# A hybrid decoder layer on eight cores: group norm's end, w_in by column blocks, a new order of the pieces

## The chip, the cores and the metric

The kernel runs on the 8 cores of one Trainium2 chip, each with a sequence and 16 decode tokens of its own. Nothing passes between the cores. The metric is device microseconds of the slowest core, and the median of several runs is compared. Engines are named as in the profile: TensorE (PE), VectorE (DVE), ScalarE (ACT), GpSimd (POOL) and SyncE (SP), which issues all the transfers.

## The reference, cut to what matters

A decoder layer (D = 1024, T = 2048 prompt positions per core, 16 decode tokens per core):

```
h    = rmsnorm(x) * g1
proj = h @ w_in                       # 512 pool columns, then 1792: r k v (512 each), zw za (64 each), zg (128)
pool = windowed means of proj[:, :512] minus the token, @ pool_w, * pool_scale
ps   = p + (previous p - p) * mu      # token shift of the 1792 columns
# 8 heads x 64: decay from tanh(zw), a from za, gate g from sigmoid(zg); kk normalised per head
S    = S * decay + (S @ -kk) (x) (kk * a) + v (x) k ;   y = S @ r
y    = ((y - mean) * rsqrt(var + eps)) * ln_x_g + ln_x_b       # group norm, per head
y    = (y + (sum(r * k * r_k)) * v) * g                         # bonus, gate
x    = x + concat(pool, y) @ w_out
x    = x + square(relu(rmsnorm(x) * g2 @ w_up)) @ w_down
out  = rmsnorm(x) * gf
```

The decode tokens do the same with states given to them. Outputs are both results and the new states.

## The kernel before, in words

The prompt is worked on in 16 tiles of 128 positions. The front works on super-tiles of two tiles (256 positions), of which there are 8. The work is cut into named pieces, each with its part on every engine:

- Front of a super-tile: `norm` (two tiles: ScalarE normalises xin into hnb, TensorE transposes, VectorE copies to hT), `u` (pool projection) with `band` and `mixp` (pool means and map), 14 `ts` (128 columns of the shifted projection each: 0 and 1 are zw/za and zg, then r, k, v of each of four head pairs hp), `lora` (tanh, sigmoid), 4 `sig` (decay and a), and per head pair `kk` (norm of k), `cum` (cumulated decay) and `pre` (operands of the recurrence).
- Local part of a tile: `tr` (transposes), `amat` (chunk matrices, masked by VectorE), `neu` levels 0 to 5 (a triangular inverse by doubling; ScalarE empties UW and LW, VectorE QB).
- Recurrence, two chunks of 64: `x`, `sa`, `m`.
- Group norm and output of a tile: `gbn` (bonus into Cb), `gsq`, `gvar` (T1 = y times rsqrt), `gfin` (gate matmul on TensorE, and on VectorE for each hp T1 = T1 * ln_x_g + Cb, then mixT = (T1 + ln_x_b) * gate: eight operations of 128 columns), `out` (matmuls with w_out, residual into xo, stored to x1).
- Decode tokens: `s_...` pieces, and `wo` (w_out rows cast), `w0` (the first MLP weights through one staging buffer), `xl`, `h2`, `up`.

Every engine runs the pieces in an order of its own. A piece gets a place on a time line of slots (one per tile) from `spread`; a number from SHIFT is added, and one from LATER for that engine; `in_order` sorts by the sum. Pieces of one kind keep their own sequence. SyncE goes through TensorE's order and issues transfers where a piece has some, waiting there for what frees the buffer. The waits between engines are counts on semaphores, so each engine stands in order behind its own.

The start: `sync_program` loads w_in in eight chunks of 128 rows (stgw, three buffers), and VectorE scales each by norm1_g into WIN ahead of all its pieces. `u` 0 and `s_tok` 0 wait for the eighth ("wi7"); the pieces of super-tile 0 come after `s_tok`.

The MLP (MORDER, the same for all engines) takes d_ff in four blocks fb of 1024. For each it runs `up` (8 of 128 columns, over groups of four tiles; group 1 is the decode tokens), evicted by ScalarE's relu into rl (two buffers) and squared by VectorE into actT, and `dn` (two halves per tile, VectorE adds into X1). In block 0 the `h2` pieces of the next group (ScalarE's copy into xb16, TensorE's transposes, VectorE's copy into H2T) are woven between the ups. VectorE waits ahead of MORDER for the prompt's state stores (wkv_p).

Of the kernel before, what the change touches and what calls it, by code (L numbers as in the profile page):

```python
# [175 lines left out]
def build_program():  # L176
# [18 lines left out]
    with es:  # L195
# [38 lines left out]
        WOUT = M.alloc("WOUT", [128, 8, D], BF16)  # L234
        POOLW = M.alloc("POOLW", [128, 4, 128], BF16)
# [37 lines left out]
        BK = [M.alloc(f"BK{i}", [128, 2, 8, 64], BF16) for i in range(2)]; VT = [M.alloc(f"VT{i}", [128, 8, VW], BF16) for i in range(2)]  # L273
        UB = [M.alloc(f"UB{i}", [128, 2, 8, CH], BF16) for i in range(2)]; KA = [M.alloc(f"KA{i}", [128, 2, 8, CH], BF16) for i in range(2)]
# [45 lines left out]
        H2Ts = M.alloc("H2Ts", [128, 8, NS], BF16); actTs = M.alloc("actTs", [128, 8, NS], BF16); accS = M.alloc("accS", [128, 8, NS], F32)  # L320
# [27 lines left out]
        DVE_LOAD = steps("dve_load", [f"pd{i}" for i in range(3)] + ["wi0", "wi1", "wi2", "poolw", "l12a", "l12b", "glo"] + [f"rko{hp}" for hp in range(4)] + [f"wi{c}" for c in range(3, 8)])  # L348
# [47 lines left out]
        PE_GATE = steps("pe_gate", ["g"]); DVE_FIN = steps("dve_fin", [f"{k}{hp}" for hp in range(4) for k in "sg"])  # L396
# [5 lines left out]
        PE_UP = steps("pe_up", ["p"]); ACT_UP = steps("act_up", ["rl"]); DVE_UP = steps("dve_up", ["sq"])  # L402
        PE_DN = steps("pe_dn", ["p"]); DVE_DN = steps("dve_dn", ["x"])
# [4 lines left out]
        def front(st):  # L408
            out = [(("norm", 2 * st), 1.2), (("norm", 2 * st + 1), 1.2), (("u", 2 * st), 1.8), (("u", 2 * st + 1), 1.8), (("ts", 14 * st), 1.0),
                   (("ts", 14 * st + 1), 1.0), (("band", st), 1.2), (("lora", st), 0.8)]  # L410
            if st == 0:
                out[2:2] = [(("s_norm", 0), 1.0)] + [(("s_tok", k), 1.8) for k in range(5)]
                out[-1:] = [(("s_tr", 0), 0.5), (("lora", 0), 0.8), (("s_z", 0), 0.5)]
            out += [(("sig", 4 * st + hp), 1.0) for hp in range(4)] + [(("mixp", st), 1.0)]
            for hp in range(4):
                n, i = 14 * st + 2 + 3 * hp, 4 * st + hp
                out += [(("ts", n), 1.0), (("ts", n + 1), 1.0), (("kk", i), 0.9), (("cum", i), 1.0), (("ts", n + 2), 1.0), (("pre", i), 2.4)]
            return out
# [23 lines left out]

        for slot in range(-1, NTILE + 1):
# [18 lines left out]

        def shifted(p):
            kind, i = p[0], p[1]
            if kind[:2] == "s_" or kind in ("wo", "w0", "plt", "fin", "rs", "xl", "h2", "up"):
                return p
            if kind == "neu":
                return (kind, p[2])
            return (kind, i % {"norm": 2, "u": 2, "ts": 14, "sig": 4, "kk": 4, "cum": 4, "pre": 4, "x": 2, "sa": 2, "m": 2}.get(kind, 1))
# [3 lines left out]
            ("norm", 0): 0.03, ("norm", 1): -0.062,  # L473
            ("s_tok", 0): 0.047, ("s_tok", 1): 0.002, ("s_tok", 2): 0.009, ("s_tok", 3): 0.015, ("s_tok", 4): -0.002,
            ("u", 0): -0.01, ("u", 1): 0.087,
            ("ts", 0): 0.043, ("ts", 1): 0.028, ("ts", 2): -0.142, ("ts", 3): -0.131, ("ts", 4): 0.205, ("ts", 5): -0.073, ("ts", 6): 0.023, ("ts", 7): -0.291, ("ts", 8): -0.036, ("ts", 9): -0.123, ("ts", 10): 0.043, ("ts", 11): -0.054, ("ts", 12): -0.534, ("ts", 13): 0.115,
            ("band", 0): 0.105,
            ("s_tr", 0): -0.001,
            ("lora", 0): -0.018,
            ("s_z", 0): 0.097,  # L480
            ("sig", 0): 0.081, ("sig", 1): 0.022, ("sig", 2): 0.023, ("sig", 3): 0.316,
            ("mixp", 0): -0.054,
            ("kk", 0): -0.08, ("kk", 1): -0.046, ("kk", 2): -0.016, ("kk", 3): 0.019,
            ("cum", 0): -0.027, ("cum", 1): -0.001, ("cum", 2): -0.087, ("cum", 3): 0.172,
            ("pre", 0): 0.058, ("pre", 1): -0.037, ("pre", 2): -0.036, ("pre", 3): 0.001,
            ("s_lora", 0): 0.006,
            ("s_pool", 0): -0.027,
            ("s_bh", 0): 0.182,
            ("s_pmix", 0): -0.041,
            ("wo", 0): 0.07, ("wo", 1): -0.257, ("wo", 2): 0.042, ("wo", 3): -0.054, ("wo", 4): 0.009, ("wo", 5): 0.443, ("wo", 6): 0.079, ("wo", 7): -0.094,  # L490
# [1325 lines left out]
```

## Time and profile before

| | |
|---|---|
| median of 3 runs | 1133.04 us (1129.57 to 1155.95) |
| profiled execution | 1139.71 us, span of its slowest core (6) 1138.2 us |
| spans of the 8 cores | 1126.1 to 1138.2 us |
| TensorE busy | 949.4 us, 83% |
| VectorE busy | 648.0 us, 57% |
| ScalarE busy | 561.8 us, 49% |
| GpSimd busy | 186.8 us, 16% |

The profiled execution is one that was recorded; its span runs from the first to the last instruction of its slowest core. Busy shares are means over stages with different limits, so a stage is read by its own window.

### The profile page before, as it was taken

Reading aid. Unit: us, or ns where it says so; the run is one execution under the profiler, and the core shown is the slowest. Engines: PE = TensorE matmul, PEld = TensorE weight load, DVE = VectorE, ACT = ScalarE, POOL = GpSimd, SP = SyncE. Lnnn points to the kernel's source line nnn. Section 1 sums busy time; section 2 is a strip of 40 time slices with the busy share of each in tenths; the row PEclk is TensorE's granted clock in tenths of the full one; section 3 lists DMA queues with packets and bytes.
Section 4 is the critical chain, followed back from the end, with each engine's and each line's share of the span. In section 5 each row is a group of like instructions: output and inputs, shape, how many; then the busy total and the mean of one; then the engine's idle time right before and its main releaser. Section 6 shows DMA issues by size and latency. Waiting matters only on the chain.

```text
span 1138.2 us, 28651 instructions; the slowest of 8 cores (1126.1 to 1138.2 us)
## 1 busy us (share of the span) xinstructions
PE 949.4 (83%) x11749; PEld 548.9 (48%) x11824; DVE 648.0 (57%) x1264; ACT 561.8 (49%) x1136; POOL 186.8 (16%) x247
## 2 busy tenths in 40 slices
PE   0276789788888889798667878799999999999996
PEld 0054556556565656565444344344444454444442
DVE  1345687979788896968664244434433443334544
ACT  3066878777786978877435331431231124113432
POOL 0022133535344442423110000000000000000000
PEclk9997889899898999999877989999999999999998
DMA  8811231021212121010455631322240223001121
GB/s 246 289 42 44 86 113 59 26 90 39 95 58 94 58 76 50 24 41 22 132 187 181 213 112 56 128 94 75 78 145 1 74 59 128 1 1 75 72 79 74
DMA packets 30107, 99.94 MB, mean 88 GB/s; under 512 B 5356, under 2 KB 6282, under 8 KB 28938
## 3 DMA queue, kind: packets, MB, share of 16 engines
q1 hardware_dynamic: 29978, 98.11, 26.3%
q8 instruction: 94, 1.54, 0.6%
q14 instruction: 35, 0.29, 0.1%
HBM read 78.71 MB, written 19.85 MB: 87 GB/s over the span
## 4 chain that ended last, share of the span: by engine, by line
PE 60%; DVE 12%; ACT 11%; issue 8%; DMA 7%; SPq 1%; POOL 1%; ACTq 0%; DVEq 0%; POOLq 0%
PE ps L907 20%; PE ps L933 18%; PE ps L1044 6%; DMA stgw<-w_in 3%; PE ps L1216 3%; PE ps L1006 2%; DMA stgm<-w_up 2%; PE ps L1058 1%; ACT TMP L1579 1%; DVE UB L1356 1%; PE ps L1121 1%; PE ps L1114 1%; DVE QB L1361 1%; DMA wkv_p<-BHR 1%; ACT LW L1618 1%
## 5 line engine op out<-in xcount | busy, mean ns | idle before, releaser
L907 PE MATMUL ps<-H2T,WUP 128*128 128x512 bf16 x1002 | 234.7, 393 | 3.9 <-DVE H2T L1269 2.6
L933 PE MATMUL ps<-WDN,actT 128*128 128x512 bf16 x1001 | 225.7, 383 | 3.1 <-ACT rl L1547 1.9
L1547 ACT ACTIVATE rl<-ps 128x512 bf16<-128x512 f32 (+1 forms) x160 | 80.5, 514 | 294.6 <-PE ps L907 288.6
L907 PEld LDWEIGHTS ps<-H2T,WUP 128*128 128x128 bf16 x1024 | 102.3, 101 | 130.1 <-issue 35.3
L933 PEld LDWEIGHTS ps<-WDN,actT 128*128 128x128 bf16 x1024 | 100.5, 99 | 122.9 <-issue 5.0
L1514 DVE SCALAR_TENSOR_TENSOR X<-ps,rs,X 128x512 f32<-128x512 f32 x128 | 94.6, 748 | 104.9 <-PE ps L933 93.7
L1282 DVE TENSOR_TENSOR actT<-rl 128x512 bf16<-128x512 bf16 x128 | 54.1, 425 | 155.0 <-ACT rl L1547 154.9
L1044 PE MATMUL ps<-hT,WIN 128*128 128x257 bf16 x896 | 125.7, 291 | 5.6 <-DVE VBF L1316 2.2
L1044 PEld LDWEIGHTS ps<-hT,WIN 128*128 128x128 bf16 x896 | 87.6, 104 | 28.4 <-DVE VBF L1316 3.8
L1579 ACT ACTIVATE TMP<-ps,pder 128x256 f32<-128x256 f32 x112 | 53.3, 477 | 41.6 <-PE ps L1044 41.2
L1361 DVE TENSOR_TENSOR QB<-ps,QB 128x512 bf16<-128x512 f32 x80 | 54.7, 683 | 7.5 <-PE ps L1133 7.2
L1618 ACT ACTIVATE LW<-ps 128x512 bf16<-128x512 f32 x80 | 47.9, 598 | 3.4 <-PE ps L1121 3.3
L1735 POOL TENSOR_TENSOR Mf<-Mt,WC 128x260 f32<-128x260 f32 x32 | 27.6, 863 | 130.4 <-DVE Mt L1365 130.4
L1530 ACT ACTIVATE WDN<-stgm 128x1024 bf16<-128x1024 f32 x32 | 33.7, 1052 | 27.7 <-DMA stgm<-w_down 27.7
L1616 ACT ACTIVATE UW<-ps 128x512 bf16<-128x512 f32 x64 | 38.0, 594 | 12.9 <-PE ps L1114 12.7
L1133 PE MATMUL ps<-QB,LW 64*64 64x64 bf16 x1280 | 35.2, 197 | 10.4 <-DVE QB L1361 8.6
L1058 PE MATMUL ps<-KK,honesf 128*128 128x256 f32 x64 | 26.3, 499 | 20.2 <-ACT KK L1598 16.2
L1675 ACT ACTIVATE xb<-X 128x1024 bf16<-128x1024 f32 x16 | 16.9, 1056 | 46.5 <-DVE X L1514 46.5
L1519 DVE SCALAR_TENSOR_TENSOR X<-X,yrs,GF 128x1024 f32<-128x1024 f32 x16 | 20.5, 1284 | 28.4 <-ACT yrs L1677 28.4
L1703 POOL TENSOR_TENSOR KF<-Kb,KF 128x256 f32<-128x256 f32 x32 | 25.3, 790 | 64.2 <-DVE Kb L1316 62.8
L1216 PE MATMUL ps<-WOUT,mixP 128*128 128x512 bf16 x113 | 30.7, 391 | 5.3 <-DVE Rb L1316 3.0
L1121 PE MATMUL ps<-LW,UW 64*64 64x64 bf16 x1024 | 27.9, 196 | 7.8 <-ACT LW L1618 7.8
(263 smaller groups left out, 1686.6 us busy)
## 6 DMA issues: line engine op xcount, KB each, us to landing
stgm<-w_up SPq DMA_DIRECT2D x32, 512.0 KB, 3.8
stgm<-w_down SPq DMA_DIRECT2D x32, 512.0 KB, 3.9
stgw<-w_in SPq DMA_DIRECT2D x8, 1152.0 KB, 14.4
xin<-x SPq DMA_DIRECT2D x16, 512.0 KB, 6.0
xo<-x SPq DMA_DIRECT2D x16, 512.0 KB, 4.1
x<-xo SPq DMA_DIRECT2D x16, 512.0 KB, 2.8
X<-x SPq DMA_DIRECT2D x16, 512.0 KB, 6.3
y<-X SPq DMA_DIRECT2D x16, 512.0 KB, 2.7
```

What stands on the lines that cost most here:

```text
L907: o = pe.matmul(pb[:, 0:ncols], lhsT=WUP[fb % 2][:, c, fc * 128:(fc + 1) * 128], rhs=rhs, start=(c == 0), stop=(c == 7))
L933: o = pe.matmul(pb[:, :], lhsT=actT[:, fc, k * 128:(k + 1) * 128], rhs=WDN[fb % 2][:, fc, dh * 512:(dh + 1) * 512], start=(fc == 0), stop= ...
L1044: o = pe.matmul(pb[:, 0:ST + 1], lhsT=WIN[:, c, 512 + j * 128:512 + (j + 1) * 128], rhs=hT[:, c, :], start=(c == 0), stop=(c == 7))
L1121: o = pe.matmul(pb[pr, e * CH:(e + 1) * CH], lhsT=uw[pr, e, :], rhs=lw[pr, e, :], start=True, stop=True)
L1216: o = pe.matmul(pb[:, :], lhsT=w, rhs=WOUT[:, c, dh * 512:(dh + 1) * 512], start=(c == 0), stop=(c == 7))
L1282: dve.tensor_tensor(out=dst, in0=rl[o % 2][:, 0:ncols], in1=rl[o % 2][:, 0:ncols], op=ALU.mult)._wait_ge(*ACT_UP.at(o, "rl")).then_inc(DVE ...
L1361: dve.tensor_tensor(out=QB[i % 2][:], in0=h8(PS[BL.bank((p, "q"))][:, :]), in1=QB[i % 2][:], op=ALU.add)._wait_ge(*PE_NQ.at(i, f"q{lv}")). ...
L1514: dve.scalar_tensor_tensor(out=xa[:, ds], in0=PS[BM.bank((p, dh))][:, :], scalar=rs2[:, tcol:tcol + 1], in1=xa[:, ds], op0=ALU.mult, op1=A ...
L1547: act.activation(out=rl[o % 2][:, 0:ncols], in_=PS[plan.bank(p)][:, 0:ncols], func=AF.Relu)._wait_ge(*PE_UP.at(o, "p")).then_inc(ACT_UP.se ...
L1579: act.activation(out=TMP[i % 3][:], in_=PS[BF.bank(p)][:, 1:ST + 1], func=AF.Copy, scale=OMMU(j))._wait_ge(*PE_TS.at(i, "p")).then_inc(ACT ...
L1616: act.activation(out=UW[lv % 2][:], in_=h8(PS[BL.bank((p, "u"))][:, :]), func=AF.Copy)._wait_ge(*PE_NU.at(i, f"u{lv}")).then_inc(ACT_NU.se ...
L1618: act.activation(out=LW[(lv + 1) % 2][:], in_=h8(PS[BL.bank((p, "l"))][:, :]), func=AF.Copy)._wait_ge(*PE_NL.at(i, f"l{lv}")).then_inc(ACT ...
```

## The change

Four things.

1. *Group norm's end.* ScalarE does T1 = ln_x_g * T1 + ln_x_b, as four activations with a scale and a bias from memory, and VectorE then T1 + Cb and the product with the gate, each 512 wide.
2. *w_in by column blocks.* Nine blocks of 256 columns (all 1024 rows, runs of 1 KB), in the order of BLOCKS: z, r k v of head pairs 0 and 1, r k v of 2 and 3, the pool columns. VectorE scales a block by eight 256-wide operations, as a piece `wi` in its order; the small weights are pieces `wl`. The pieces of super-tile 0 wait for their own block. `s_tok`, `u` 0 and 1, `band` 0 and `mixp` 0 stand after the blocks. xin and the constants are loaded first, X1s, w_out's first rows and the pool state in other places.
3. *Order of the pieces.* New numbers in SHIFT and LATER, for all pieces and engines; pieces placed before slot 1 have numbers of their own ("first").
4. *MLP.* ScalarE follows ACT_MORDER, in which each h2 that came right behind an up stands two pieces earlier. The decode tokens' eight ups of a block are one piece `us` (64 matmuls into one bank, one relu, one square). VectorE's wait for wkv_p at the head of MORDER is gone, and one for the x1 stores stands ahead of h2 4.

The diff, cut (the tables of numbers are some 300 lines; the rows of `sig` for all and for ScalarE stand for them):

```diff
+WB = 256
+BLOCKS = (2048, 512, 1024, 1536, 768, 1280, 1792, 0, 256)
...
+            wi = lambda *bs: [(("wi", b), 1.0) for b in bs]
+            return (norms + wi(0) + zs + wi(1) + lora + [(("wl", 0), 1.0)] + sigs + wi(2) + heads[0][:4] + wi(3) + heads[0][4:] + heads[1] + [(("wl", 1), 1.0)]
+                    + wi(4, 5, 6) + heads[2] + heads[3] + wi(7, 8))
...
+        SAMPLE = {-1: [("s_norm", 0)] + [("s_tok", k) for k in range(5)] + [("s_tr", 0), ("s_z", 0), ("s_lora", 0), ("s_pool", 0), ("s_pmix", 0)], 0: [("s_bh", 0), ("s_sig", 0), ("s_kk", 0)],
...
+        POOL0 = [(("u", 0), 1.8), (("u", 1), 1.8), (("band", 0), 1.2), (("mixp", 0), 1.0)]
+        spread(-1, POOL0)
...
-            ("sig", 0): 0.081, ("sig", 1): 0.022, ("sig", 2): 0.023, ("sig", 3): 0.316,
+            ("sig", 0): -0.132, ("sig", 1): 0.317, ("sig", 2): 0.184, ("sig", 3): -0.13,
...
-                ("sig", 0): 0.009, ("sig", 1): -0.07, ("sig", 2): 0.016, ("sig", 3): 0.123,
+                ("sig", 0): 0.174, ("sig", 1): -0.15, ("sig", 2): 0.069, ("sig", 3): 0.108,
...
+        ACT_MORDER = list(MORDER)
+        for j, p in enumerate(MORDER):
+            if p[0] == "h2" and MORDER[j - 1][0] == "up":
+                ACT_MORDER[j - 2:j + 1] = [p] + ACT_MORDER[j - 2:j]
...
+            for ti in range(2):
+                sp.dma_start(out=xin[ti][:, :], in_=x_d[ti * 128:(ti + 1) * 128, :]).then_inc(d_xin[ti].sem, 16)
+            sp.dma_start(out=CB[:, :], in_=cst_d[:, :]).then_inc(d_cst.sem, 16)
+            for b, c0 in enumerate(BLOCKS):
+                if b >= 3:
+                    sp.wait_ge(*DVE_WI.at(b - 3, "c"))
+                sp.dma_start(out=stgw[b % 3][:], in_=w_in_d[:, c0:c0 + WB].rearrange("(c p) n -> p c n", p=128)).then_inc(d_stg[b % 3].sem, 16)
...
+            for c in range(2):
+                sp.dma_start(out=xo[c][:, :], in_=w_out_d[c * 128:(c + 1) * 128, :]).then_inc(d_wo[c].sem, 16)
+            sp.wait_ge(*DVE_WI.at(8, "c"))
...
+                elif p[0] == "us":
...
+                    for fc in range(8):
+                        for c in range(8):
+                            o = pe.matmul(pb[:, fc * NS:(fc + 1) * NS], lhsT=WUP[fb % 2][:, c, fc * 128:(fc + 1) * 128], rhs=H2Ts[:, c, 0:NS], start=(c == 0), stop=(c == 7))
+                    o.then_inc(PE_US.sem, 1)
...
+                    if st == 0 and (m == 0 or m >= 2 and (m - 2) // 3 % 2 == 0):
+
+                        pe.wait_ge(*DVE_WI.at(0 if m == 0 else 1 + (m - 2) % 3 + (m - 2) // 6 * 3, "c"))
...
+                elif kind == "wi":
+                    for c in range(8):
+                        o = dve.tensor_scalar(out=WIN[:, c, BLOCKS[i]:BLOCKS[i] + WB], in0=stgw[i % 3][:, c, :], scalar1=G1(c), scalar2=None, op0=ALU.mult)
...
                 elif kind == "gfin":
-                    pb = h4(PS[BF.bank(p)][:, :])
-                    dve.wait_ge(*DVE_VAR.at(i, "t1"))
+                    dve.wait_ge(*ACT_FIN.at(i, "n3"))
+                    dve.tensor_tensor(out=T1[:], in0=T1[:], in1=Cb[i % 2][:], op=ALU.add)._wait_ge(*DVE_CB.at(i, "cb")).then_inc(DVE_FIN.sem, 1)
...
+                    dve.wait_ge(*DVE_FIN.at(i, "s"))
+                    dve.tensor_tensor(out=mixT[i % 2][:], in0=T1[:], in1=h4(PS[BF.bank(p)][:, :]), op=ALU.mult)._wait_ge(*PE_GATE.at(i, "g")).then_inc(DVE_FIN.sem, 1)
...
-            dve.wait_ge(*DVE_END.at(0, "rs")); dve.wait_ge(*d_wkvp.at(4)); dve.wait_ge(*d_pout.at(1)); dve.wait_ge(*d_shp.at(1))
+            dve.wait_ge(*DVE_END.at(0, "rs")); dve.wait_ge(*d_pout.at(1)); dve.wait_ge(*d_shp.at(1))
...
+                elif kind == "gfin":
+                    for hp in range(4):
+                        act.activation(out=T1[:, hp, :], in_=T1[:, hp, :], func=AF.Identity, scale=LNG8(hp), bias=LNBc(hp))._wait_ge(*DVE_VAR.at(i, "t1")).then_inc(ACT_FIN.sem, 1)
```

## Rows read from the trace of the kernel before

**Rows 1.** TensorE's busy tenths in 40 slices of the span.

```profile
PE   0276789788888889798667878799999999999996
```

**Rows 2.** Windows of core 6: stretch, length, busy us of each engine.

```profile
core 6: us, PE busy (x) PEld busy (x) DVE busy (x) ACT busy (x) POOL busy (x), PEclk, DMA share, GB/s
...
25.00:50.00 25.00, 0.55 (x2) 0.25 (x3) 11.73 (x17) 0.00 (x0) 0.00 (x0) 1.00 0.89 299
...
75.00:100.00 25.00, 14.86 (x72) 9.38 (x70) 15.26 (x30) 17.43 (x37) 10.83 (x17) 0.75 0.00 1
...
105.00:187.00 82.00, 66.39 (x1436) 48.74 (x1436) 59.73 (x125) 58.80 (x129) 23.79 (x30) 0.90 0.24 77
...
316.00:381.50 65.50, 56.60 (x1138) 39.12 (x1138) 55.71 (x110) 49.44 (x106) 27.03 (x32) 0.92 0.20 67
...
443.30:505.30 62.00, 52.73 (x1128) 37.03 (x1132) 49.21 (x113) 50.12 (x110) 19.36 (x27) 1.00 0.11 38
```

**Rows 3.** Chain that ended last, at the start: start us, us, what.

```profile
47.05 1.42 DVE WIN L1241
...
49.45 9.75 PE ps L960 x40
```

**Rows 4.** TensorE in order of time, the first transposes of tile 0.

```profile
104.66 0.63 PE L1071 MATMUL ps<-CB,BT 64*64 64x64 bf16 x16
```

**Rows 5.** Chain that ended last, out matmuls of tiles 0 and 10.

```profile
187.18 3.40 PE ps L1216 x15
...
505.33 3.40 PE ps L1216 x15
```

**Rows 6.** Waits of TensorE, 643 to 1138 us.

```profile
PE ps L893 <- ACT xb L1540: 13.1, 8, 1.6
PE ps L907 <- DVE H2Ts L1269: 6.9, 1, 6.9
PE ps L933 <- ACT rl L1547: 1.9, 2, 1.7
```

**Rows 7.** Waits of VectorE, 643 to 1138 us.

```profile
DVE X L1514 <- DMA wkv_p<-BHR: 11.2, 1, 11.2
```

**Rows 8.** VectorE's instructions by line and shape, whole span: busy us, mean ns.

```profile
L1384 DVE SCALAR_TENSOR_TENSOR T<-T,pder,Cb 128x128 f32<-128x128 f32 x64 | 26.0, 407 | 0.0
L1262 DVE TENSOR_SCALAR WUP<-stgm,pcol 128x1024 bf16<-128x1024 f32 x32 | 24.7, 771 | 15.8 <-DMA stgm<-w_up 15.8
L1387 DVE SCALAR_TENSOR_TENSOR mixT<-T,pcol,ps 128x128 bf16<-128x128 f32 x64 | 22.3, 348 | 6.9 <-PE ps L1203 5.0
...
L1333 DVE TENSOR_TENSOR Bb<-KKN,AS 128x256 f32<-128x256 f32 x32 | 21.0, 656 | 1.1
...
L1241 DVE TENSOR_SCALAR WIN<-stgw,pcol 128x2304 bf16<-128x2304 f32 x8 | 11.4, 1420 | 28.0 <-DMA stgw<-w_in 28.0
...
L1377 DVE TENSOR_TENSOR T<-ps,Sq 128x512 f32<-128x512 f32 x16 | 10.9, 680 | 3.9 <-ACT Sq L1629 3.9
...
L1446 DVE TENSOR_TENSOR S<-S,St 128x512 f32<-128x512 f32 x8 | 5.5, 692 | 0.8
```

**Rows 9.** ScalarE's instructions by line and shape, whole span.

```profile
L1579 ACT ACTIVATE TMP<-ps,pder 128x256 f32<-128x256 f32 x112 | 53.3, 477 | 41.6 <-PE ps L1044 41.2
...
L1557 ACT ACTIVATE hnb<-xin,rsd 128x1024 bf16<-128x1024 f32 x16 | 18.4, 1148 | 0.5
...
L1603 ACT ACTIVATE E<-CUM 128x256 f32<-128x256 f32 x32 | 12.9, 403 | 0.0
...
L1602 ACT ACT_TABLE_LOAD x9 | 11.5, 1283 | 0.2
```

**Rows 10.** ScalarE in order of time, two activations of a sig piece.

```profile
437.03 0.47 ACT L1592 ACTIVATE SG<-ps,pcol 128x256 f32<-128x256 f32 x1
437.39 0.47 ACT L1593 ACTIVATE AS<-ps,pcol 128x256 f32<-128x256 f32 x1
```

**Rows 11.** Waits of TensorE, 250 to 505 us.

```profile
PE ps L1100 <- DVE LW L1350: 5.0, 8, 1.4
...
PE ps L1078 <- DVE QB L1361: 2.4, 6, 0.5
```

More of the change, by code:

```diff
@@ L408, in front @@
         def front(st):
[L409 to L414, printed above, removed]
+            norms, us = [(("norm", 2 * st + k), 1.2) for k in range(2)], [(("u", 2 * st + k), 1.8) for k in range(2)]
+            zs = [(("ts", 14 * st), 1.0), (("ts", 14 * st + 1), 1.0)]
+            band, mixp, lora = [(("band", st), 1.2)], [(("mixp", st), 1.0)], [(("lora", st), 0.8)]
+            sigs = [(("sig", 4 * st + hp), 1.0) for hp in range(4)]
+            heads = []
             for hp in range(4):
                 n, i = 14 * st + 2 + 3 * hp, 4 * st + hp
-                out += [(("ts", n), 1.0), (("ts", n + 1), 1.0), (("kk", i), 0.9), (("cum", i), 1.0), (("ts", n + 2), 1.0), (("pre", i), 2.4)]
-            return out
+                heads += [[(("ts", n), 1.0), (("ts", n + 1), 1.0), (("kk", i), 0.9), (("cum", i), 1.0), (("ts", n + 2), 1.0), (("pre", i), 2.4)]]
+            if st:
+                return norms + us + zs + band + lora + sigs + mixp + sum(heads, [])
+            wi = lambda *bs: [(("wi", b), 1.0) for b in bs]
+            return (norms + wi(0) + zs + wi(1) + lora + [(("wl", 0), 1.0)] + sigs + wi(2) + heads[0][:4] + wi(3) + heads[0][4:] + heads[1] + [(("wl", 1), 1.0)]
+                    + wi(4, 5, 6) + heads[2] + heads[3] + wi(7, 8))
         local = lambda ti: [(("tr", ti), 1.5), (("amat", ti), 3.5)] + [(("neu", ti, lv), 1.7 if lv < 4 else 1.0) for lv in range(6)]
@@ L455, in build_program @@
                 spread(slot, [(("w0", k), 1.0) for k in range(4 * (slot - NTILE + 3), 4 * (slot - NTILE + 4))])
+        for p in SAMPLE[-1]:
+            PLACE[p] = 0.5 * PLACE[p] - 0.5
         spread(NTILE - 2, [(("xl", t), 1.0) for t in range(NEARLY)])
@@ L468, in shifted @@
                 return (kind, p[2])
-            return (kind, i % {"norm": 2, "u": 2, "ts": 14, "sig": 4, "kk": 4, "cum": 4, "pre": 4, "x": 2, "sa": 2, "m": 2}.get(kind, 1))
+            return (kind, i % {"norm": 2, "nt": 2, "u": 2, "ts": 14, "sig": 4, "kk": 4, "cum": 4, "pre": 4, "x": 2, "sa": 2, "m": 2}.get(kind, 1))
         SHIFT = {
-            ("norm", 0): 0.03, ("norm", 1): -0.062,
-            ("s_tok", 0): 0.047, ("s_tok", 1): 0.002, ("s_tok", 2): 0.009, ("s_tok", 3): 0.015, ("s_tok", 4): -0.002,
@@ L475, in build_program @@
[L475 to L480, printed above, removed]
-            ("sig", 0): 0.081, ("sig", 1): 0.022, ("sig", 2): 0.023, ("sig", 3): 0.316,
@@ L482, in build_program @@
[L482 to L490, printed above, removed]
@@ new lines, in build_program @@
+            ("gbn", 0): -0.516,
+            ("gfin", 0): 0.18,
+            ("gsq", 0): 0.992,
+            ("gvar", 0): -0.079,
+            ("h2", 0): 0.334, ("h2", 1): -0.38, ("h2", 2): -0.325, ("h2", 3): -0.403,
+            ("kk", 0): -0.086, ("kk", 1): -0.064, ("kk", 2): -0.179, ("kk", 3): 0.129,
+            ("lora", 0): -0.06,
+            ("m", 0): 0.058, ("m", 1): -0.04,
+            ("mixp", 0): 0.294,
+            ("neu", 0): -0.001, ("neu", 1): 0.101, ("neu", 2): -0.038, ("neu", 3): 0.017, ("neu", 4): -0.069, ("neu", 5): 0.267,
@@ new lines, in build_program @@
+            ("norm", 0): -0.18, ("norm", 1): -0.098,
+            ("out", 0): -0.083,
+            ("plt", 0): 0.058,
+            ("pre", 0): 0.294, ("pre", 1): -0.11, ("pre", 2): 0.129, ("pre", 3): -0.29,
+            ("rs", 0): 3.162,
+            ("s_bh", 0): 0.768,
+            ("s_gn", 0): 0.671,
+            ("s_kk", 0): -0.419,
+            ("s_lora", 0): 0.383,
+            ("s_norm", 0): 0.177,
+            ("s_out", 0): 1.831,
+            ("s_pmix", 0): 0.808,
+            ("s_pool", 0): 0.359,
```

451 lines of the change are left out of this document (263 added, 188 removed), and 57 rows, old and new, of tables (LATER, SHIFT).

## The prediction, made before the change was run

> **What bounds the kernel now.** I read TensorE's busy line by slices first. It shows three stages: a start in which it is idle, a long middle at six to nine tenths, and an MLP at nine from the 27th slice on [rows 1]. The windows put numbers on them. From 25 to 50 us TensorE works 0.55 of 25 us and VectorE 11.73, while the DMA engines are 0.89 busy. From 316 to 505 us each of three two-tile windows has TensorE at 53 to 57, VectorE at 49 to 56 and ScalarE at 49 to 50 of 62 to 65.5 us: three engines near the limit and none at it [rows 2].
>
> The chain gives the cause of the start: w_in arrives by rows, so no output column is complete before the eighth chunk. That chunk is scaled at 47.05, and the first product of w_in starts at 49.45, with the decode tokens (9.75 us) ahead of the prompt [rows 3]. Then all fourteen shifted projections, the sigmoids and the four heads' preparation of super-tile 0 run one behind the other with nothing beside them: the first local transposes (tr of tile 0) start at 104.66 and the first out matmuls at 187.18 [rows 4, 5]. From there tiles leave at an even pace: tile 10 at 505.33, 31.8 us each [rows 5]. So what the start saves is handed on only if this pipe starts earlier and keeps its pace.
>
> In the MLP I read the waits of TensorE: 13.1 us in 8 waits for ScalarE's xb (h2 pieces between ups), 6.9 us in one for H2Ts, 1.9 us for rl [rows 6]. VectorE stood 11.2 us before its first MLP operation for the wkv_p stores [rows 7].
>
> **The change part by part.** The profiled execution took 1139.71 us (span 1138.2), 6.7 above the median of 1133.04. I sum the savings in that execution and take them off the median.
>
> *Start.* The bytes are the same, in nine 1.05 MB column blocks of 1 KB runs instead of eight row chunks. The DMA engines already moved 299 GB/s in the 25 us up to 50 [rows 2], so I leave the last block where the last chunk landed, at 47 us. What moves is the work. The ts pieces of z need only block 0, those of heads 0 and 1 blocks 1 to 3, those of heads 2 and 3 blocks 4 to 6. VectorE's scaling grows: a 2304-wide one takes 1420 ns and a 1024-wide one 771 [rows 8], so about 0.25 fixed and 0.51 per thousand columns, which gives 0.36 for 256. Starts can overlap, so I bound the 72 of them by 18 and 26 us, against 11.4 now. From block 0's landing (about 14 us) to 47 there are 33 us, and VectorE must also do some 20 us of ts, cum and pre. It is nearly full, not over. Behind wi 8 (2.5 us) its order still has cum 3, three ts, two pre (five operations each, of 656 ns [rows 8] and less), the pool weights and two hT copies: some 11 us, so tr of tile 0 at about 60. A second limit gives nearly the same. TensorE's order has norm 2 ahead of tr 0, and SyncE issues the x tiles 2 and 3 only after it has waited for wi 8 and has queued BHR, pls, two w_out rows, sprev and the pool state ahead of them, 2.3 MB or 8 us at 300 GB/s. They land near 59, and a norm takes ScalarE about 2.9 us (two passes of about 1148 ns and small ones [rows 9]). I take 62: 43 us earlier than 104.66.
>
> What no longer stands ahead of tr 0 stands behind it: the tokens (9.75), band, mixp and s_tr, about 12 us of TensorE. Between 105 and 187 us TensorE had 15.6 us of idle [rows 2]; I let it hide half of them and charge 6. Start: **-37**. Bounds: -50 (tr at 55, everything hidden) and -20 (w_in 10 us later, nothing hidden).
>
> *Group norm's end.* VectorE loses four 407 ns and four 348 ns operations a tile, 3.02 us, and gains two 512-wide ones. The nearest rows are 692 for an all-SBUF sum and 680 for one with PSUM [rows 8], 1.37 together: -1.65 a tile. ScalarE gains four 128-wide activations. Its 256-wide ones start 0.36 us apart (437.03, 437.39) [rows 10]; with half the columns and one more operand from memory I take 0.35, 1.4 us a tile. An operand from memory does cost something: TMP with its scale from pder takes 477 ns, E with a constant one 403 at the same width [rows 9].
>
> By the Trainium skill, ScalarE: Activation LUTs, *What ACT_TABLE_LOAD costs*, such an operand adds about 93 ns, and a 128-wide activation with two would take about 0.39 back to back, an estimate. The sum would have 1.55 us a tile instead of 1.4. The 74 ns between those rows are a little less.
>
> The new order pays ScalarE back. Sorted by PLACE + SHIFT + LATER, ScalarE's pieces change between sigmoid or tanh (lora, sig, s_z, s_sig) and Ln or Exp (norm, cum, gvar, ...) 33 times before, and the trace has 33 table loads (six groups, the largest of 9 [rows 9]). After the change I count 25, because the fourth sig of a super-tile no longer falls behind a cum or gvar. Eight loads of 1283 ns [rows 9] are 10.3 us; in the middle it is two loads, 2.6 us, in each super-tile against 2.8 us of new activations. So ScalarE stands even and VectorE gains 3.3 us per super-tile.
>
> How much of that reaches the end? From 250 to 505 us (8 tiles) TensorE's waits for VectorE, from LW, QB, Rb and xo, sum to 17 us, 2.2 a tile [rows 11], which has the first and the last of five. Taking half of 1.65, 0.8 a tile: **-13** over 16 tiles. Bounds: -26 (all of it) and +10 (ScalarE's later work, LW and UW evictions above all, wait behind the four).
>
> *Order of the pieces otherwise.* I can price no single shift and take 0, with -15 and +15 as bounds: the explicit waits of TensorE in those 8 tiles are about 33 us, and a better or worse order moves half of them.
>
> *MLP.* ACT_MORDER puts each h2 two ups earlier on ScalarE, so that xb is there when TensorE comes to its transposes: 8 waits, -13.1. What is late next is rl of those two ups, by one 1.05 us activation, with eight PSUM banks before TensorE notices. VectorE no longer waits for wkv_p, so X and H2Ts run at about 645: -6.9. Its new wait ahead of h2 4 is for x1 stores that were issued before 637. The us piece makes one relu and one square of eight: the 1.9 us of rl waits go. TensorE's 64 small matmuls remain. MLP: **-22**, bounds -24 and -12.
>
> *Sum:* -37 - 13 - 22 = -72. 1139.7 - 72 = 1068 in such an execution, **1061** by the median.
>
> **Rivals.**
>
> *The load gets slower.* 1 KB runs are new and no row shows one of that size alone. The 9.4 MB now take about 33 us of the 47. If the rate falls by a third, the last block lands near 62 and the start gives about 20 instead of 37: 1078, and to 1095 if VectorE's 72 scalings fall behind as well. For it: the engines are already 0.89 busy. Against it: they moved 299 GB/s with transfers of many shapes under way at once [rows 2]. The Trainium skill, DMA: Bandwidth & Descriptors, *Why small descriptors are slow (HBM only)*, puts about three cycles on a packet; over the 32 beats of a 1 KB run that is 9%, an estimate, or 3 us here, 1064.
>
> *The order gives more.* The middle's two-tile windows hold 53 us of TensorE at full clock (443 to 505) in 62 to 65.5 us [rows 2]. If VectorE's relief and the new order take 5 us from each of six windows, that is 30 against my 13, and a higher granted clock in the first 100 us (0.75 between 75 and 100 [rows 2], so half of the time at 1.2 GHz) adds to it: 1035.
>
> *Group norm's end crosses to ScalarE and VectorE waits there* (the slower side). VectorE runs in order. Its first wide operation now waits for ScalarE's fourth activation, which waits for T1 behind whatever is queued on a ScalarE that is 78% busy. QB sums, masks and Mb stand behind it, and the recurrence behind those. A wait of w us in each of 16 tiles costs 16 w. At 4.5 us it eats all 72, and the kernel is slower than before; at 2 us it is 1093. For it: two engine crossings where VectorE ran alone. Against it: between VectorE's gvar and gfin four or five of its pieces stand in the new order, and between ScalarE's gvar and gfin as many, several us on each. At 6 us, time 1157.
>
> *The middle doesn't start earlier.* If tokens and norm 2 hold tr 0 until 75 us, 24 are left of 37: 1074, within the first rival's range.
>
> **How the numbers follow.** Forecast (1045 to 1078) 0.60; load or first tiles late (1078 to 1100) 0.18; order gives more (1020 to 1045) 0.14; waits on ScalarE of 2 us and more (1090 to 1133) 0.05; of over 4.5 us 0.03. The predicted time is the forecast's 1061. The range 1030 to 1098 takes in the start's and the MLP's bounds and leaves out about 2 in 10. A measurement here can tell about 2%, 22.7 us: faster means below 1110. All of the first three cases and most of the fourth are: faster 0.93, same 0.05, slower 0.02.
>
> **What would show it.** Right: ts matmuls from about 16 us, tr of tile 0 near 62, the first out near 150, 25 table loads, L893's waits gone and no wait for wkv_p, out to out near 31. Wrong: w_in landing past 55, a VectorE wait of microseconds before the first wide sum in each tile, or a middle pace above 32.5, which gives back 14 us and more of what the start saved.

## The result and the profile after

The changed kernel takes 1071.53 us (median; 1070.57 to 1072.52) against 1132.3 us for the kernel before: a ratio of 0.9471, interval 0.9448 to 0.9494. Faster, by 60.8 us where 72 were forecast. Its profiled execution took 1072.52 us (span 1071.0, core 3).

One core's trace is one sample, and the start differs by 3 to 6 us from core to core. So the stages are given as medians over the eight cores of each profiled execution, read from the first out matmul of tiles 0 and 15:

```
stage                    before    after   moved   forecast
span's start to out 0     186.3    166.1   -20.2     -37
out 0 to out 15           443.0    424.8   -18.2     -13
out 15 to the end         500.6    476.2   -24.4     -22
span                     1130.2   1066.7   -63.5     -72
```

In some executions the cores of one die (0 to 3 or 4 to 7) run at a lower granted clock, which a median of times below counts and its ratio leaves out, and before's profiled execution has it on cores 4 to 7 in the last stage: 506.0 us at a clock of 0.96 to 0.97, against 497.7 at 0.98 to 0.99 on cores 0 to 3. By cores 0 to 3 alone the last stage moved by -21.7 and the span by -59.1, so the last two rows of the table say too much.

TensorE is busy in the first slices now, as forecast [rows 1]:

```profile
PE   2568879887988999987758799999999999999996
```

The windows of core 3 [rows 2]; the last columns are granted clock, DMA share and GB/s:

```profile
25.00:50.00 25.00, 12.90 (x67) 8.41 (x68) 19.18 (x57) 12.15 (x25) 5.21 (x8) 0.65 0.80 220
50.00:75.00 25.00, 17.32 (x91) 8.94 (x91) 18.24 (x46) 18.18 (x37) 8.72 (x12) 0.67 0.54 171
75.00:100.00 25.00, 19.78 (x366) 12.49 (x364) 11.80 (x24) 14.77 (x32) 2.18 (x2) 1.00 0.35 115
```

TensorE and VectorE work while w_in lands, at 220 GB/s where 299 were moved before (medians of the eight cores: 238 and 271), and TensorE at a clock of 0.65, so in part at the lower of its two levels (1.2 and 2.4 GHz). The transposes of tile 0 [rows 4], in TensorE's order of time, with a token product ahead of them and the second super-tile's first product (ts 14) behind:

```profile
69.98 1.89 PE L1101 MATMUL ps<-WIN,hTs 128*16 128x512 bf16 x8
...
75.31 0.44 PE L1221 MATMUL ps<-CB,BT 64*64 64x64 bf16 x16
...
79.62 1.06 PE L1190 MATMUL ps<-hT,WIN 128*128 128x257 bf16 x8 [0.50 <-DVE hT L1430]
```

The chain's out matmuls of tiles 0 and 10 [rows 5] are 29.9 us a tile apart, 31.8 before:

```profile
167.38 3.45 PE ps L1370 x16
...
466.82 3.45 PE ps L1370 x16
```

VectorE's and then ScalarE's rows for the new operations [rows 8, 9] (busy us, mean ns, then idle before it):

```profile
L1460 DVE TENSOR_SCALAR WIN<-stgw,pcol 128x256 bf16<-128x256 f32 x72 | 21.3, 368 | 7.8 <-DMA stgw<-w_in 7.8
...
L1541 DVE TENSOR_TENSOR T<-T,Cb 128x512 f32<-128x512 f32 x16 | 14.1, 880 | 1.5 <-ACT T L1799 1.5
...
L1545 DVE TENSOR_TENSOR mixT<-T,ps 128x512 bf16<-128x512 f32 x16 | 11.0, 688 | 1.9 <-PE ps L1357 0.3
```

```profile
L1799 ACT ACTIVATE T<-T,pcol,pder 128x128 f32<-128x128 f32 x64 | 26.3, 491 | 5.0 <-DVE T L1538 5.0
...
L1769 ACT ACT_TABLE_LOAD x10 | 12.8, 1283 | 0.2
```

ScalarE's table loads are 25 in six groups, this the largest, as counted; they were 33. From out 0 to out 10 they fell from 20 to 10, two in each super-tile as the prediction has it; ahead of out 0 they rose from 10 to 14. In the MLP the waits of [rows 6] and [rows 7] are gone. One of TensorE's that was not there before has come up behind the last out:

```profile
PE ps L1074 <- ACT WDN L1697: 6.5, 1, 6.5
```

### The profile page after: what moved, and what is told of

It reads as the page before. It is cut to its first block, busy times and chain, and to the rows that moved or that the text cites. A ratio compares the mean times of both kernels' runs of the same rounds, so it can differ in the third digit from the quotient of the medians.

```text
span 1071.0 us, 28696 instructions; the slowest of 8 cores (1063.0 to 1071.0 us)
## 1 busy us (share of the span) xinstructions
PE 931.9 (87%) x11824; PEld 543.5 (51%) x11824; DVE 648.0 (61%) x1204; ACT 570.3 (53%) x1164; POOL 186.2 (17%) x247
## 4 chain that ended last, share of the span: by engine, by line
PE 68%; DVE 10%; ACT 9%; issue 6%; DMA 5%; SPq 1%; POOL 0%; DVEq 0%; ACTq 0%
PE ps L1038 20%; PE ps L1074 20%; PE ps L1190 7%; PE ps L1370 5%; DMA stgw<-w_in 3%; DMA stgm<-w_up 2%; PE ps L1147 2%; PE ps L1283 2%; PE ps L1264 2%; PE ps L1271 1%; PE ps L1349 1%; DVE WIN L1460 1%; DVE UB L1517 1%; PE ps L1208 1%; ACT L1750 1%
## 5 line engine op out<-in xcount | busy, mean ns | idle before, releaser
L1038 PE MATMUL ps<-H2T,WUP 128*128 128x512 bf16 x1024 | 225.1, 379 | 0.0
L1714 ACT ACTIVATE rl<-ps 128x512 bf16<-128x512 f32 x128 | 75.7, 596 | 227.3 <-PE ps L1038 224.7
L1038 PEld LDWEIGHTS ps<-H2T,WUP 128*128 128x128 bf16 x1024 | 99.4, 98 | 118.4 <-issue 0.6
L1686 DVE SCALAR_TENSOR_TENSOR X<-X,yrs,GF 128x1024 f32<-128x1024 f32 x16 | 20.6, 1284 | 28.4 <-ACT yrs L1851 28.4
L1283 PEld LDWEIGHTS ps<-QB,LW 64*64 64x64 bf16 x1280 | 28.8, 114 | 14.9 <-DVE QB L1522 9.7
L1885 POOL TENSOR_TENSOR KT<-KF,E 128x256 bf16<-128x256 f32 x32 | 25.1, 785 | 64.5 <-ACT E L1770 64.5
L1264 PE MATMUL ps<-UW,LW 64*64 64x64 bf16 x768 | 22.7, 202 | 14.8 <-DVE BK L1506 9.8
L1370 PE MATMUL ps<-WOUT,mixP 128*128 128x512 bf16 x128 | 35.2, 400 | 0.0
```

The lines of the kernel that those rows point to most:

```text
L1038: o = pe.matmul(pb[:, 0:ncols], lhsT=WUP[fb % 2][:, c, fc * 128:(fc + 1) * 128], rhs=H2T[t0 // 4][:, c, :], start=(c == 0), stop=(c == 7))
L1264: o = pe.matmul(pb[pr, e * CH:(e + 1) * CH], lhsT=lw[pr, e, :], rhs=uw[pr, e, :], start=True, stop=True)
L1283: o = pe.matmul(pb[pr, e * CH:(e + 1) * CH], lhsT=lw[pr, e, :], rhs=QB[i % 2][pr, e, :], start=True, stop=True)
L1370: o = pe.matmul(pb[:, :], lhsT=w, rhs=WOUT[:, c, dh * 512:(dh + 1) * 512], start=(c == 0), stop=(c == 7))
L1714: act.activation(out=rl[o % 2][:, 0:ncols], in_=PS[plan.bank(p)][:, 0:ncols], func=AF.Relu)._wait_ge(*PE_UP.at(o, "p")).then_inc(ACT_UP.se ...
```

## The experiments

Twelve kernels, in the order of the questions. `moved(engine, piece, ahead_of)` moves one piece in one engine's order. The start is told for all eight cores in one table below.

**Group norm's end, put back into the changed kernel, and put alone into the kernel before.**

```diff
 # gn_back: after, with before's end
-    four act.activation(Identity, scale=LNG8, bias=LNBc); two wide dve.tensor_tensor
+    eight dve.scalar_tensor_tensor
 # gn_alone: before, with after's end
+    seq = ORDERS["ACT"]; seq.remove(("gfin", i))
+    seq.insert(seq.index(("x", 2 * i + 3)), ("gfin", i))
 # gn_alone_early: the same, but
+    seq.insert(seq.index(("neu", i + 2, 1)), ("gfin", i))
```

> The changed kernel with group norm's end put back to eight VectorE operations a tile, all orders as changed. Theory (the predicted term: VectorE's time lies in the cycle of a tile): slower than the changed kernel by 10 to 19 us, 1082 to 1090; first out still near 167, first to eleventh out back from 299 to 310 to 318 us. Rival (the orders carry the shorter tiles, group norm's end lies beside other work): 1070 to 1075, out to out unchanged. Table loads of ScalarE stay 25 by both.

> The kernel before with only group norm's end changed (four activations and two VectorE operations; the four activations stand on ScalarE just ahead of the second chunk's x of the next tile), loads, orders and MLP as before. Theory: 5 to 13 us faster than before, 1119 to 1127, with 33 table loads as before, so the loads are the orders' doing. Rival (four activations in a ScalarE order that was not made for them add w us a tile to its 16 tiles): 0 to 20 us slower than before, 1132 to 1152.

> The kernel before with only group norm's end changed, as in the run named gn_alone, but the four activations stand earlier on ScalarE: ahead of the first level's evictions of the tile two later (neu, level 1), where ScalarE waited 2 us for TensorE in gn_alone, instead of behind them. Theory (the loss of gn_alone, 31 us of VectorE waiting for the four activations in ten tiles, is their place in ScalarE's order, not their 1.65 us): 8 to 15 us faster than before, 1118 to 1125, and the wait of VectorE for them gone. Rival (ScalarE as the bound in the old orders, wherever they stand): still 5 to 19 us slower than before, 1138 to 1152.

Measured: gn_back 1100.61 us, ratio to before 0.9703 (0.9672 to 0.9735); gn_alone 1152.19, 1.0167 (1.0142 to 1.0191); gn_alone_early 1145.19, 1.0126 (1.0109 to 1.0144). From out 0 to out 15, medians of the cores; the column on the right has the new load and MLP as well:

```
                     orders before        orders after
eight on VectorE         443.0                445.4
four and two       460.5, early 455.1         424.8
```

Neither part gains in the middle alone: with the new orders and the old end it takes 2.4 us more, which is less than the 421.7 to 425.3 us by which the kernels below with the changed kernel's middle differ, so nothing can be told there; the new end loses 12 to 17 in the two places tried for it. Together they gain 18. The waits show why. First TensorE in gn_back, from out 0 to out 10; then in the changed kernel; then VectorE in gn_alone; then TensorE in gn_alone_early (us, times, longest):

```profile
PE ps L1283 <- DVE QB L1522: 21.0, 11, 4.0
```

```profile
PE ps L1283 <- DVE QB L1522: 5.0, 3, 2.0
```

```profile
DVE T L1385 <- ACT T L1634: 30.9, 10, 4.1
```

```profile
PE ps L1119 <- ACT LW L1620: 14.8, 10, 2.1
```

With eight operations in VectorE's queue the Neumann sums QB behind them come late: 21.0 us of TensorE's waits, 5.0 with the wide ones. In the old orders the four activations find no room on ScalarE in either place: behind the evictions VectorE waits 30.9 us for them, and ahead of the evictions LW is late, 14.8 us, 2.9 in the same line of before, and VectorE still waits 11.9 us for them. The theory for gn_back was right in direction and its size too small: 29 us slower than the changed kernel by the medians, 26 by the ratios, where 10 to 19 were expected. Out 0 to out 10 took 316.5 us, inside its 310 to 318; the loss went on behind tile 10. gn_alone and gn_alone_early both went to the rival, 19 and 14 us slower than the kernel before: the earlier place gave back 5.

**What holds the start.**

```diff
 # wi_early
+    moved("DVE", ("wi", 5), ("pre", 0)); moved("DVE", ("wi", 6), ("cum", 1))
+    moved("DVE", ("wi", 7), ("cum", 2)); moved("DVE", ("wi", 8), ("ts", 10))
 # load_8k
-    in_=w_in_d[:, c0:c0 + WB].rearrange("(c p) n -> p c n", p=128)
+    in_=w_in_d.rearrange("(p c) n -> p (c n)", c=8)[:, b * 8 * WB:(b + 1) * 8 * WB].rearrange("p (c n) -> p c n", c=8)
 # u_late
+    PE: ts 12, ts 13, kk 3 ahead of u 0; ACT: kk 3, cum 3, ts 13 ahead of u 0
+    DVE: s_norm ahead of norm 2; SP: x tiles 2, 3 ahead of the wait for wi 8
 # combo1: wi_early + u_late + w0_early
 # start2: combo1, and
+    PE, DVE: tr 0, amat 0 ahead of s_norm; ACT: s_norm, tr 0 ahead of u 0
 # start2_8k: start2 + load_8k
 # start3: wi_early + w0_early + x tiles 2, 3 early, and
+    ACT: norm 2 ahead of s_norm; norm 3, s_norm ahead of s_tok 0
+    PE: s_norm, s_tok 0, band 0 behind norm 3; DVE: s_norm ahead of amat 0
```

> The changed kernel with w_in blocks 5 to 8 scaled earlier in VectorE's order (block 5 ahead of the first head's six products, 6 ahead of the second scan, 7 ahead of the third, 8 ahead of the third head's first shift), everything else as changed. Theory (the third buffer and VectorE's order hold the last blocks back): last scaling done near 53 to 55 instead of 61, first head transposes near 69 to 71 instead of 75.3, total 1065 to 1068. Rival (the transfers in runs of 1 KB set the pace): VectorE just waits longer for the blocks, transposes within 2 us of 75.3, total 1070 to 1075.

> The changed kernel with each block of w_in read as 128 runs of 8 KB instead of 1024 runs of 1 KB (a block then holds other rows of w_in than the multiplications mean, so the values of the output differ; sizes, counts and orders are the same). Theory (VectorE's and TensorE's orders hold the start): blocks land 3 to 6 us earlier, transposes at 70 to 74, total 1066 to 1071. Rival (run length is all of the missed part of the start): transposes at 62 to 64, total 1058 to 1061. Traffic: above 290 GB/s in full windows against 216 to 282.

> The changed kernel with the first two u pieces (the pool columns, which need the last two blocks of w_in) behind the last two shifted products and the last head's norm sum on TensorE, and behind that head's activations on ScalarE, and x rows 2 and 3 fetched before SyncE waits for the last block. Theory (these two orders hold the first head transposes): transposes at 70 to 73 instead of 75.3, first out 2 to 4 us earlier, total 1067 to 1070. Rival (what is behind the transposes, 72.7 us of TensorE work and the second stage's products in the 92 us up to the first out, sets the first out): transposes earlier, first out within 1.5 us of 167.4, total 1070 to 1074.

> The edits of wi_early, u_late and w0_early in one kernel. Theory (orders hold the start): transposes at 65 to 70, first out at 160 to 164, and with the 5 us of w0_early a total of 1058 to 1064. Rival (the start is given back behind the transposes, as in wi_early): first out within 2 us of 167.4, only w0_early's part stays, 1065 to 1069.

> combo1 with three more moves: the first head transposes and first products of tile 0 (tr, amat) ahead of the sample's transposes, the pool band and the second stage's norm on TensorE and VectorE, and the sample's norm with its table load (4 us on ScalarE at 61 us in wi_early) behind the last head's activations. Theory (the start is held by several orders in a row, ScalarE's last): first head transposes at 69 to 72 against a median of 74.2 over the changed kernel's cores and 76.9 in combo1, first out at 161 to 165 against 166.1, total 1056 to 1062. Rival (what stands behind the transposes, the second stage's norm and products, sets the first out): transposes earlier, first out at 165 to 169, total 1062 to 1068.

> start2 with the blocks of w_in read in runs of 8 KB as in load_8k (blocks then hold other rows of w_in, so the values differ). Theory (run length and orders are limits side by side, each of which hides most of the other's gain: 2.1 us for wi_early alone, 2.6 us for load_8k alone): transposes 5 us or more ahead of start2's, at 63 to 67, and the two gains together more than their sum. Rival (run length matters no more than alone): transposes within 3 us of start2's.

> wi_early and w0_early together, u pieces as in the changed kernel, and the second stage's norm brought forward: x rows 2 and 3 fetched before SyncE waits for the last block, their norm on ScalarE ahead of the sample's norm, their transposes on TensorE straight behind the last head's norm sum, and the sample's transposes, its first token product and the pool band behind them. Theory (the second stage's first product sets the first out, at about 79.6 us in the changed kernel and 82.4 in start2, where the first head transposes came 5.4 us earlier and the first out 2.3 us later): first product of the second stage at 71 to 76, first out at 160 to 164 against 166.1, total 1055 to 1060. Rival (the sum of TensorE's work before the first out sets it, whatever comes first): first out at 165 to 168, total 1061 to 1066.

load_8k and start2_8k put other rows of w_in into a block, so their outputs are not the layer's; sizes and orders are the same. Measured, medians over eight cores (us); the last two columns are the times and the ratios to before. w0_early is shown further below and stands here for its start:

```
            tr 0   ts 14  out 0  out 0 - tr 0  out 0 - ts 14
before     104.4  113.7   186.3      82.0          72.6
after       74.2   78.5   166.1      92.0          87.6   1071.5  0.9471
wi_early    72.0   76.6   165.2      93.2          88.7   1074.3  0.9472 (0.9439-0.9505)
load_8k     71.5   75.9   164.7      93.2          88.9   1070.4  0.9436 (0.9401-0.9471)
u_late      75.7   80.1   168.0      92.3          87.9   1073.9  0.9498 (0.9478-0.9519)
combo1      76.9   81.2   169.1      92.2          87.9   1067.6  0.9452 (0.9432-0.9471)
w0_early    73.1   77.5   165.4      92.3          87.9   1062.6  0.9404 (0.9382-0.9427)
start2      68.8   82.4   168.4      99.6          86.0   1068.8  0.9448 (0.9428-0.9468)
start2_8k   66.3   80.4   166.3      99.9          85.9   1069.2  0.9434 (0.9402-0.9466)
start3      71.1   81.6   168.1      97.0          86.5   1066.0  0.9414 (0.9378-0.9451)
```

Wherever tr 0 lies, between 66 and 77 us, the first out comes 86 to 89 us behind ts 14. start2 brings the transposes 5.4 us forward and the first out 2.3 us back, as its rival had it; its TensorE has tr 0, a token product and ts 14 at

```profile
67.70 0.44 PE L1251 MATMUL ps<-CB,BT 64*64 64x64 bf16 x16
...
73.22 3.57 PE L1131 MATMUL ps<-WIN,hTs 128*16 128x512 bf16 x8 [1.43 <-DVE hTs L1591]
...
82.41 3.57 PE L1220 MATMUL ps<-hT,WIN 128*128 128x257 bf16 x16 [0.50 <-DVE hT L1460]
```

wi_early and load_8k moved tr 0 by 2 us each (69 to 71 was expected of wi_early, 70 to 74 of load_8k) and the first out by 1. u_late and combo1 missed what their theories said of the start, tr 0 at 70 to 73 and at 65 to 70: it came later, at 75.7 and 76.9, and their times fell to the rivals. TensorE stood at kk 3 for ScalarE (4.1 us in combo1), the u pieces came later for it, and they still read the hT that the next norm overwrites. In the times of combo1, start2, start2_8k and start3 stands w0_early's gain (below), and none of them is faster than w0_early alone.

The theory that came of start2, that the second super-tile's first product sets the first out, fits all nine kernels from after on, over the 7 us that ts 14 moved among them; start3, made to use it, did not bring ts 14 forward. Its second super-tile's hT was ready at 75.5 us on core 3, 3.8 ahead of the changed kernel's, but the sample's pieces and the band stood ahead of ts 14, with TensorE waiting 4.2 us for tr 0 and the token product at half clock:

```profile
72.35 0.64 PE L1245 MATMUL ps<-CB,BT 64*64 64x64 bf16 x16 [4.20 <-DVE BT L1524]
...
76.53 3.57 PE L1125 MATMUL ps<-WIN,hTs 128*16 128x512 bf16 x8 [1.40 <-DVE hTs L1585]
...
82.32 1.06 PE L1214 MATMUL ps<-hT,WIN 128*128 128x257 bf16 x8
```

Its theory missed, and the rival came, that the sum of TensorE's work before the first out sets it (165 to 168 us and 1061 to 1066 expected, 168.1 and 1066.0 measured, so on its upper edge). In the nine kernels TensorE is busy 109 to 112 us up to the first out, 68 to 72 of them behind ts 14, so they do not tell the two apart. No run had ts 14 ahead of 75.9; what an earlier one would give was not tried.

Of the two causes tried for the late tr 0, VectorE's order and the run length, neither explains it alone: VectorE's order gave 2.1 us, run length 2.6, and in start2_8k run length 2.5 again, not the 5 expected of two limits side by side. load_8k's transfers are faster in a stretch in which w_in blocks land (the changed kernel's window on core 3, then load_8k's on core 1):

```profile
26.00:38.00 12.00, 8.42 (x44) 5.71 (x44) 7.22 (x22) 4.87 (x11) 2.16 (x4) 0.59 0.92 232
```

```profile
26.00:38.00 12.00, 7.69 (x46) 4.94 (x46) 7.84 (x25) 7.59 (x16) 2.96 (x5) 0.86 0.93 274
```

These are 232 against 274 GB/s (290 was expected), but core 3 is one of the slow ones: over the eight cores the medians are 249 and 267, 7% apart, at DMA shares of 0.91 to 0.98 and 0.85 to 0.96. At the first out it is 1.4 to 2.1 us. The Trainium skill, DMA: Bandwidth & Descriptors, *Why small descriptors are slow (HBM only)*, gives about three cycles of overhead on a packet, from which the prediction's estimate for 1 KB runs was 9%; the medians agree with it.

**The MLP.**

```diff
 # mlp_back
-    ACT_MORDER[j - 2:j + 1] = [p] + ACT_MORDER[j - 2:j]
+    dve.wait_ge(*d_wkvp.at(4))   # ahead of the MLP, as before
 # w0_early
+    moved("ACT", ("w0", 12), ("gsq", 15)); moved("ACT", ("w0", 13), ("gfin", 15))
+    moved("ACT", ("w0", 14), ("xl", 4)); moved("ACT", ("w0", 15), ("up", 0, 0, 7))
+    moved("PE", ("w0", 14), ("out", 15))   # SyncE follows this order
```

> The changed kernel with ScalarE back in the MLP's common order (no conversion of a later tile two pieces ahead) and VectorE waiting again for the final state's transfers ahead of the MLP; the sample's single piece of the up projection stays. Theory (the terms of the prediction, 13.1 and 6.9 us): from the last out to the end 18 to 21 us longer than in the changed kernel, total 1086 to 1092, both waits of TensorE back. Rival (the wait of 6.5 us for the last chunk of the first w_down block, which came up at the same place, covers the wait for the final state's transfers): 12 to 15 us longer, 1083 to 1087.

> The changed kernel with the conversions of the last four chunks of the first w_down block some pieces earlier on ScalarE and the fetch of the last one ahead of SyncE's wait for the last out. Theory (the 6.5 us that TensorE waits at the MLP's first down projection is a wait on the path): that wait under 1.5 us, total 4 to 6.5 us less, 1065 to 1068. Rival (the pieces moved ahead hold back the last tiles' group norm and outs by as much, or the next wait takes its place): 1069 to 1073.

Measured: mlp_back 1093.34 us, 0.9670 (0.9646 to 0.9694); out 15 to the end 498.4 us, 22.2 more than the changed kernel. Its waits of TensorE, then of VectorE, from out 15 on:

```profile
PE ps L1024 <- ACT xb L1706: 13.1, 8, 1.6
PE ps L1073 <- ACT WDN L1696: 5.7, 1, 5.7
PE ps L1048 <- DVE H2Ts L1411: 4.6, 1, 4.6
```

```profile
DVE X L1680 <- DMA wkv_p<-BHR: 15.9, 1, 15.9
```

The theory holds, a little above its range of 18 to 21: h2's 13.1 us are back, and of the wait for the stores 4.6 us reach TensorE beside the WDN wait.

w0_early: 1062.61 us, 0.9404 (0.9382 to 0.9427), the fastest of all; its interval lies below the changed kernel's. Out 15 to the end is 468.7 us on every core but for 0.3, 7.5 less, and 9.2 less between the two profiled cores. That is more than the wait of 6.5, and more than the 4 to 6.5 expected. Behind the wait the changed kernel's first down products (`dn`) ran slowly; its first two dn pieces, its windows at and behind the wait, and the first two dn pieces of w0_early:

```profile
610.28 6.44 PE L1074 MATMUL ps<-WDN,actT 128*128 128x512 bf16 x16 [6.49 <-ACT WDN L1697]
...
616.93 3.63 PE L1074 MATMUL ps<-WDN,actT 128*128 128x512 bf16 x16
```

```profile
603.80:610.28 6.48, 0.00 (x1) 0.03 (x2) 0.76 (x3) 1.91 (x3) 0.00 (x0) 0.92 0.70 186
610.28:616.70 6.42, 6.42 (x18) 2.17 (x19) 0.75 (x1) 0.69 (x1) 0.00 (x0) 0.55 0.95 309
616.70:623.00 6.30, 6.30 (x94) 3.89 (x94) 2.61 (x5) 0.80 (x2) 0.00 (x0) 1.00 0.98 331
```

```profile
606.17 3.61 PE L1084 MATMUL ps<-WDN,actT 128*128 128x512 bf16 x16
...
610.00 3.63 PE L1084 MATMUL ps<-WDN,actT 128*128 128x512 bf16 x16
```

Sixteen matmuls take 6.44 us at a granted clock of 0.55 and 3.61 at full clock: 6.5 + 2.8 = 9.3. On the other cores the wait was 5.1 to 6.1 us, and the first sixteen matmuls behind it ran at 0.59 to 0.74; in w0_early all eight cores have them at 1.00.

## Why the prediction came out as it did

*Start, -37; measured -20.2: the step that failed.* tr 0 was to come at 62 us and the first out at 150, 88 behind it. By the medians tr 0 came at 74.2 and the first out 92.0 behind it.

The load was the first part. The last block was to land at 47 us; it landed at 55.3 on core 3 and at 54.0 by the median, and its scaling ended at 61.0 on core 3. In the 25 us up to 50 the eight cores moved 214 to 256 GB/s, and 264 to 299 before; the forecast had taken core 6's 299 [rows 2], the highest. Blocks 7 and 8 could be issued only at 40.7 and 46.8, after the scalings that free their buffers, and behind them stood orders on three engines, of which start2 took out 5.4 us.

The second part weighs more. I took tr 0 for the milestone that the first out follows, with 6 us charged for the work put behind it. start2_8k shows that it is not: there the last block landed at 47.9 us (median), as forecast, and tr 0 came at 66.3, and still the first out came at 166.3, 99.9 behind it. In these runs the first out goes with ts 14, and behind that TensorE is busy 11.6 us longer. Whether ts 14 itself sets the first out, or the sum of TensorE's work, stays open. No run loads w_in by rows in the new orders, so what of the 20 us gained is the blocks' and what the orders' is not shown. Windows of before and of after, from ts 14 to out 0:

```profile
113.50:187.20 73.70, 58.96 (x1299) 44.05 (x1295) 54.73 (x113) 57.25 (x126) 22.64 (x29) 0.91 0.24 78
```

```profile
79.60:167.20 87.60, 70.56 (x1401) 49.05 (x1402) 58.99 (x122) 64.89 (x139) 23.11 (x31) 0.94 0.23 76
```

The sample's token products take 6.6 us there, the u pieces 8.3 where 3.3 were. Of 35.2 us that ts 14 moved, 15 went into this stretch. The rival "the middle doesn't start earlier", tr 0 at 75 and 1074 us, is the case that came nearest to what happened. I had given it no chance of its own and put it within the first rival's range, which begins at 1078. That first rival, a slower load, has the start's size right (about 20) but not its cause: the rate fell by an eighth by the medians and not by a third, and runs of 8 KB bring 1.4 to 2.1 us at the first out. The sign that I had named for a miss, w_in landing past 55, came true on core 3 by 0.3 us (block 8 was issued at 46.8 and took 8.6 us), and not by the median. One slip in the working changed little: by its two rows a 256-wide scaling is 0.38 us and not 0.36; it took 0.368, and all 72 took 21.3, inside the bounds.

*Group norm's end, -13, and the order, 0; measured -18.2 together.* The count of operations held: VectorE 1.45 us a tile less (forecast 1.65), ScalarE's four take 1.65 us from start to end. The way through VectorE's queue is shown by gn_back. But the two terms are not separable as I summed them: the end alone costs 12 to 17 us, the orders alone change nothing that can be told, and the end on top of the new orders gains 20.6. The order's room on ScalarE turns the term's sign. I had set the table loads off against the four activations, and taken the rest of the order as 0 for want of a price; which of its moves make the room was not taken apart. The rival in which VectorE waits for ScalarE happened in gn_alone (3.1 us a tile) and not in the changed kernel (1.5 us, once).

By the Trainium skill, ScalarE: Activation LUTs, *What ACT_TABLE_LOAD costs*, the prediction's estimate for the four was 1.55 us a tile; the trace agrees: 491 ns for one and 1.65 us for four in a row are 0.386 from start to start, where I took 0.35.

*MLP, -22; measured -21.7 by cores 0 to 3 (-24.4 by all eight).* The waits that I named went, and mlp_back gives 22.2 for the two edits alone. That the sum came out so close is partly luck. I had summed core 6's waits; with no WDN wait, in w0_early, the stage is 29.0 us shorter than before (497.7 to 468.7). What I missed is that WDN wait, which came up in their place and took back 7.5 us by the medians. I could have seen it: w_down's last chunk has one stage buffer and stood behind the last out on SyncE's order.

*Sum.* The start gave 17 less and the middle 5 more, the MLP what was forecast: 1071.5 where 1061 stood.

## What to carry to other kernels

When work is moved from one busy engine to another, price it together with what makes room there: measured one at a time, one half of this change loses 12 to 17 us in the middle and the other gains nothing, and together they gain 18 us. A milestone for a pipelined start is one that the first output follows when it is moved; here tr 0 was not one, so move it alone before summing on it. When a wait on TensorE is taken out, look for the transfer that becomes last at that place, and count the slow clock behind a wait with it.

## What the runs showed of the hardware

A wait of 6.5 us of TensorE was followed by 6.4 us at a granted clock of 0.55, then 1.00 again (the windows above, core 3): the wait cost 1.4 times its length. On the five other cores whose records are complete it was 1.2 to 1.5 times.

The wide sum T + Cb, both operands in SBUF, takes 0.68 or 0.69 us in the five tiles in which GpSimd is idle beside it, and 0.84 to 1.56 in eight of the eleven in which GpSimd works (mean of all 880 ns, where I took 692). In the three others it stays at 0.68; beside it there runs GpSimd's tensor_scalar KF, which then takes 0.77 to 1.08 us where most take 0.55. The product behind the sum, with one operand in PSUM, takes 687 to 690 ns in all 16 tiles, whether GpSimd works or not. VectorE in two tiles, then GpSimd in the first of them and in one of the three:

```profile
195.49 1.56 DVE L1541 TENSOR_TENSOR T<-T,Cb 128x512 f32<-128x512 f32 x1
```

```profile
261.40 0.68 DVE L1541 TENSOR_TENSOR T<-T,Cb 128x512 f32<-128x512 f32 x1
```

```profile
195.24 1.26 POOL L1900 TENSOR_TENSOR S<-S,BX 128x512 f32<-128x512 f32 x1
196.57 1.60 POOL L1902 TENSOR_TENSOR S<-S,CB 128x512 f32<-128x512 f32 x1
...
378.96 1.08 POOL L1874 TENSOR_SCALAR KF<-AS,pcol,pder 128x256 f32<-128x256 f32 x1
```

The Trainium skill, GPSIMD Engine Reference, *1. Specifications*, says that GpSimd shares its SBUF interfaces with VectorE, in contention with VectorE instructions that have two SBUF inputs; these rows agree, and in the three tiles it is GpSimd's side that took longer.
